# Query rotation on the tensor engine in place of a second, permuted load, in a two-layer hybrid attention kernel

## The edit

Before, each head loads its raw query twice: `qraw`, and `qturn`, the same rows with neighbouring blocks of 32 partitions exchanged, by four more transfers. VectorE forms `qturn * qw_turn * sin`, where `qw_turn` holds the turned and signed RMS weights, made once for each layer by a one-column matmul on PE and two copies. Afterwards `qturn`, `qw_turn` and what makes them are gone. PE multiplies the scaled query `qw` of the 512 latent tokens by the 128x128 matrix `rotate` (float32) into PSUM, just ahead of the sums of squares and under the same signal `q_rot`. VectorE multiplies the result in PSUM by `sin` after it has seen `q_rot`, adds, and only then signals `q_roped`, for which ScalarE's first step towards the RMS factor (`ln_exp`) now waits as well as PE's first scores.

```diff
--- before.py
+++ after.py
@@ -174,7 +174,7 @@
 prompt_taken prompt_turned prompt_back prompt_stored pt_copied pv_done gated conv_in conv_clear conv_u
 conv_sum conv_out gla_in gg_in aup_clear g_logit g_z g_neg g_ln g_scan g_mid g_clamp g_factors g_smallx g_qk
 g_carried g_turned g_tok g_att g_masked g_summed g_u g_state g_o g_osq  g_ovar g_oexp g_on g_scaled g_back g_out g_saved
-y_scaled y_out ones_set tables_in q_turn""".split()
+y_scaled y_out ones_set tables_in""".split()
 
 
 
@@ -274,12 +274,10 @@
             k_var, k_ln, k_r0 = (xf[:, KVH * i:KVH * (i + 1), :] for i in range(3))
             k_cos, k_sin, k_t1, k_t2 = (xf[:, i, 0:DEC] for i in (6, 7, 10, 11))
             k_sq, k_rs = xf[:, HEADS:HEADS + KVH, :], k_ln
-            k_qw = xf[:, 6, DEC:DEC + 1]
             ck, ckt = ps_("ck", [P, P]), ps_("ckt", [P, P])
             vals = ps_("vals", [P, TT + 1, P])
             newk = ps_("newk", [P, P])
             qraw, qw, qsq = ps_("qraw", [P, TOK]), ps_("qw", [P, TOK]), ps_("qsq", [P, TOK])
-            qturn, qw_turn = ps_("qturn", [P, DEC]), ps_("qw_turn", [P, 1])
             ag = ps_("ag", [P, TOK])
             t1, t2 = ps_("t1", [P, DEC]), ps_("t2", [P, DEC])
             qr = ps_("qr", [P, DEC])
@@ -304,7 +302,6 @@
 
         lr_ps = psO[:, AT:AT + TOK]
         k_ps, k_prompt_ps = psO[:, 512:512 + DEC], psT[:, 512:512 + KVH * SEQ]
-        qw_turn_ps = psT[:, 512 + KVH * SEQ:512 + KVH * SEQ + 1]
         latent_ps = [psP[m // 2][:, m % 2 * 512:m % 2 * 512 + DEC] for m in range(GROUP_T)]
         prompt_ps, turned_ps, sums_ps = psT[:, 0:GROUP_N], psT[:, 512:512 + GROUP_N], psO
 
@@ -446,12 +443,8 @@
                 for h in range(HEADS):
                     hd = h + l * HEADS
                     sp.wait_ge(s["q_sq"], hd + SEED)
-                    sp.wait_ge(s["q_scaled"], hd * 3 + SEED)
+                    sp.wait_ge(s["q_scaled"], hd + SEED)
                     sp.dma_start(qraw[:], proj_dram[h + T_AQ]).then_inc(s["q_in"], 16)
-                    sp.wait_ge(s["q_roped"], hd)
-                    for part in range(4):
-                        sp.dma_start(qturn[part * 32:(part + 1) * 32, :],
-                                     proj_dram[h + T_AQ][(part ^ 1) * 32:((part ^ 1) + 1) * 32, 0:DEC]).then_inc(s["q_in"], 16)
                     sp.wait_ge(s["gated"], hd + SEED)
                     sp.dma_start(ag[:], proj_dram[h + T_AG]).then_inc(s["ag_in"], 16)
                     if h + 1 < HEADS:
@@ -671,7 +664,6 @@
                     pe.wait_ge(s["prompt_back"], l * len(FRONT) + K_SUMS[0] // CHUNKS)
                     for g in range(KVH):
                         pe.matmul(k_prompt_ps[:, g * SEQ:(g + 1) * SEQ], ones[:], k_sq[:, g, DEC:TOK], start=True, stop=True)
-                    pe.matmul(qw_turn_ps, rotate[:], vecs[:, l, R_Q:R_Q + 1], start=True, stop=True)
                 else:
                     pe.wait_ge(s["k_var"], 3 * l + 2)
                 pe.matmul(k_ps, ones[:], k_sq[:, step, 0:DEC], start=True, stop=True).then_inc(s["k_stat"], 1)
@@ -852,7 +844,9 @@
                             project_quarter(0, 0, n)
                         else:
                             pe.wait_ge(s["lr_done"], 2 * l + 2)
+                        pe.wait_ge(s["q_scaled"], hd + 1 + SEED)
                         pe.wait_ge(s["gated"], hd + SEED)
+                        pe.matmul(psO[:, 0:DEC], rotate[:], qw[:, 0:DEC], start=True, stop=True)
                         pe.wait_ge(s["q_sq"], hd + 1 + SEED)
                         for i in range(TT):
                             mm = pe.matmul(psO[:, TOK + i:TOK + i + 1], qsq[:, i * P:(i + 1) * P], ones[:, 0:1],
@@ -1198,7 +1192,7 @@
                     hd0 = g * GROUP + l * HEADS
                     def query_square(hd):
 
-                        act.wait_ge(s["q_in"], hd * 80 + 80)
+                        act.wait_ge(s["q_in"], hd * 16 + 16)
                         act.wait_ge(s["q_rot"], hd + SEED)
                         act.activation(qsq[:], qraw[:], ACT.Square).then_inc(s["q_sq"], 1)
 
@@ -1225,7 +1219,7 @@
                         hd = h + hd0
                         if not squared:
                             query_square(hd)
-                        ln_exp(qv[:], qb[:], qa[:], "q_r", hd + 1, "q_exp")
+                        ln_exp(qv[:], qb[:], qa[:], "q_roped", hd + 1, "q_exp")
                         act.wait_ge(s["q_n"], hd * 4 + 4)
 
                         def prob(i):
@@ -1610,7 +1604,6 @@
                     dve.wait_ge(s["k_stat"], l * KVH + step + 1 + SEED)
                     dve.tensor_scalar(k_var[:, step, 0:DEC], k_ps, 1.0 / HD, EPS, ALU.mult, ALU.add).then_inc(s["k_var"], 1)
                     if step == 0:
-                        dve.tensor_copy(k_qw, qw_turn_ps)
                         dve.tensor_scalar(k_var[:, :, DEC:TOK], k_prompt_ps.rearrange("p (a t) -> p a t", t=SEQ),
                                           1.0 / HD, EPS, ALU.mult, ALU.add).then_inc(s["k_var"], 1)
 
@@ -1666,27 +1659,24 @@
 
                 fence(dve, FENCES * l + 1)
                 dve.wait_ge(s["tables_in"], 64 * l + 32)
-                dve.wait_ge(s["k_var"], 3 * l + 2)
-                dve.tensor_copy(qw_turn[:], k_qw).then_inc(s["q_turn"], 1)
-                dve.wait_ge(s["q_turn"], l + 1)
                 for g in range(KVH):
                     hd0 = g * GROUP + l * HEADS
 
                     def head_steps(h, last=False):
                         hd = h + hd0
                         n = g * GROUP + h + occ
-                        dve.wait_ge(s["q_in"], hd * 80 + 80)
+                        dve.wait_ge(s["q_in"], hd * 16 + 16)
                         dve.tensor_scalar(qw[:], qraw[:], vecs[:, l, R_Q:R_Q + 1], None, ALU.mult).then_inc(s["q_scaled"], 1)
-                        dve.scalar_tensor_tensor(t2[:], qturn[:], qw_turn[:], sin[:], ALU.mult, ALU.mult).then_inc(s["q_scaled"], 1)
-                        dve.wait_ge(s["q_scaled"], hd * 3 + 1 + SEED)
-                        dve.tensor_tensor(t1[:], qw[:, 0:DEC], cos[:], ALU.mult).then_inc(s["q_scaled"], 1)
-                        dve.wait_ge(s["q_scaled"], hd * 3 + 3 + SEED)
-                        dve.tensor_tensor(qr[:], t1[:], t2[:], ALU.add).then_inc(s["q_roped"], 1)
+                        dve.wait_ge(s["q_scaled"], hd + 1 + SEED)
+                        dve.tensor_tensor(t1[:], qw[:, 0:DEC], cos[:], ALU.mult).then_inc(s["q_r"], 1)
                         dve.wait_ge(s["lr_done"], 2 * l + 1)
                         split_quarter(1, 0, n, hd)
                         dve.wait_ge(s["q_rot"], hd + 1 + SEED)
+                        dve.tensor_tensor(t2[:], psO[:, 0:DEC], sin[:], ALU.mult).then_inc(s["q_r"], 1)
                         dve.tensor_scalar(qv[:], psO[:, TOK:TOK + TT], 1.0 / HD, EPS, ALU.mult, ALU.add)\
                             .then_inc(s["q_r"], 1)
+                        dve.wait_ge(s["q_r"], hd * 3 + 3)
+                        dve.tensor_tensor(qr[:], t1[:], t2[:], ALU.add).then_inc(s["q_roped"], 1)
                         split_quarter(1, 1, n, hd)
                         refine(inv[:], qv[:], qa[:], mx_[:], "q_exp", hd + 1, "q_n", hd * 4).then_inc(s["q_n"], 1)
                         dve.wait_ge(s["q_n"], hd * 4 + 3)
```

## The computation

```python
def rope_2d(x):                       # x: (b, t, heads, 128), t = 512 latent tokens
    row, col = pos // GRID_W, pos % GRID_W
    def rot(xh, p):                   # xh: one half of the head, 64 wide
        ang = p[:, None] * inv[None, :]
        x1, x2 = jnp.split(xh, 2, axis=-1)          # 32 and 32
        return jnp.concatenate([x1 * cos - x2 * sin, x1 * sin + x2 * cos], axis=-1)
    return jnp.concatenate([rot(xf[..., :64], row), rot(xf[..., 64:], col)], axis=-1)

def mixer_layer(x, mod, norm_w, w_in, q_norm_w, ..., w_out, ctx):
    xn = rmsnorm(x, norm_w) * (1.0 + scale) + shift
    proj = xn @ w_in
    q = rmsnorm(aq.reshape(b, t, 8, 128), q_norm_w)
    k = rmsnorm(ak.reshape(b, t, 2, 128), k_norm_w)
    if ctx is not None:               # latent tokens
        q, k = rope_2d(q), rope_2d(k)
        k_all = jnp.concatenate([k, k_ctx], axis=1)  # 512 + 128 keys
    out_a = block_attention(q, k_all, v_all) * jax.nn.silu(ag)
    ...
    x = x + gate * (jnp.concatenate([out_a, out_b, out_c], axis=-1) @ w_out)
```

## Baseline

| | |
|---|---|
| time, median of 3 runs | 2306.15 us (2305.76 to 2306.75) |
| profiled execution, its own time | 2306.15 us |
| its span in the profile | 2304.2 us |
| PE (matmul) busy | 2206.7 us, 96% of the span |
| DVE (VectorE) busy | 1307.1 us, 57% |
| ACT (ScalarE) busy | 660.3 us, 29% |
| DMA queue q1, share of 16 engines | 44.1% |
| chain that ended last, share of PE | 85% |
| mean granted TensorE clock | 0.985 |

### Its profile

One profiled execution on the slowest core, in us unless ns is written; L12 is line 12 of the kernel. 1 busy time (PEld: TensorE's weight loads), 2 busy tenths in 40 slices (PEclk: granted clock), 3 DMA queues, 4 the chain that ended last, 5 costly groups with the idle time before them and its releaser, 6 DMA issues.

```text
span 2304.2 us, 33169 instructions
## 1 busy us (share of the span) xinstructions
PE 2206.7 (96%) x12991; PEld 1917.7 (83%) x12991; DVE 1307.1 (57%) x2559; ACT 660.3 (29%) x1026; POOL 187.7 (8%) x128
## 2 busy tenths in 40 slices
PE   5999999999999999899969999999999999989996
PEld 3578888888889988889958888888888998888995
DVE  5377787984545546565467544565354554656534
ACT  4332222221332324342133222132133232434213
POOL 0000000000000000432331000000000000043131
PEclk9999999999999999999989999999999999999998
DMA  9988676764323325444434635454332332554443
GB/s 358 384 289 280 212 235 205 231 207 128 107 70 91 98 84 164 157 161 130 119 112 158 196 119 178 133 156 142 95 106 70 91 98 84 170 161 152 126 122 112
DMA packets 354636, 362.45 MB, mean 157 GB/s; under 512 B 17222, under 2 KB 259740, under 8 KB 353884
## 3 DMA queue, kind: packets, MB, share of 16 engines
q1 hardware_dynamic: 324400, 317.39, 44.1%
q10 hardware_dynamic: 30124, 43.51, 5.2%
HBM read 301.97 MB, written 58.88 MB: 157 GB/s over the span
## 4 chain that ended last, share of the span: by engine, by line
PE 85%; DMA 4%; ACT 3%; DVE 3%; issue 2%; POOL 1%; ACTq 0%; SPq 0%; POOLq 0%; DVEq 0%
PE psP L701 30%; PE psP L736 19%; PE psP L753 9%; PE psT L711 7%; PE psO L902 3%; PE psO L876 3%; PE psP L838 2%; PE psT L848 2%; PE psT L902 2%; PE psO L662 1%; DMA old<-x_scratch 1%; PE psO L765 1%; DMA proj_scratch<-stage 1%; DMA wmod<-in_w_mod_dram 1%; PE psO L858 1%
## 5 line engine op out<-in xcount | busy, mean ns | idle before, releaser
L701 PE MATMUL psP<-x_high,high 128*128 128x512 f32 x1024 | 410.2, 401 | 15.8 <-DVE x_low L1572 15.5
L701 PE MATMUL psP<-x_high,low 128*128 128x512 f32 x1024 | 400.5, 391 | 0.0
L701 PE MATMUL psP<-x_low,high 128*128 128x512 f32 x1024 | 400.1, 391 | 0.0
L1524 DVE SCALAR_TENSOR_TENSOR macc<-mraw,cond,macc 128x384 f32<-128x384 f32 (+1 forms) x960 | 390.1, 486 | 0.0
L1096 ACT ACTIVATE high<-raw 128x1024 fp32r<-128x1024 f32 x128 | 135.2, 1059 | 518.8 <-PE psT L711 509.3
L701 PEld LDWEIGHTS psP<-x_high,high 128*128 128x128 f32 x1024 | 193.1, 189 | 68.8 <-issue 27.1
L736 PE MATMUL psP<-x_high,high 128*128 128x320 f32 x1024 | 243.8, 319 | 0.5 <-issue 0.5
L736 PE MATMUL psP<-x_high,low 128*128 128x320 f32 x1024 | 233.4, 309 | 0.0
L736 PE MATMUL psP<-x_low,high 128*128 128x320 f32 x1024 | 232.9, 309 | 0.0
L701 PEld LDWEIGHTS psP<-x_high,low 128*128 128x128 f32 x1024 | 193.0, 188 | 41.8
L701 PEld LDWEIGHTS psP<-x_low,high 128*128 128x128 f32 x1024 | 193.3, 189 | 40.2 <-issue 1.9
(11 more groups left out here) (274 smaller groups left out, 3376.1 us busy)
## 6 DMA issues: line engine op xcount, KB each, us to landing
raw<-in_w_in_dram SPq DMA_DIRECT2D x128, 512.0 KB, 5.0
wmod<-in_w_mod_dram SPq DMA_DIRECT2D x32, 1024.0 KB, 9.8
mraw<-in_w_mod_dram SPq DMA_DIRECT2D x64, 512.0 KB, 4.5
mraw<-in_w_mod_dram SPq DMA_DIRECT2D x32, 1024.0 KB, 7.4
raw<-in_w_in_dram SPq DMA_DIRECT2D x32, 1024.0 KB, 5.9
raw<-in_w_out_dram SPq DMA_DIRECT2D x64, 512.0 KB, 4.5
old<-x_scratch SPq DMA_DIRECT2D x64, 320.0 KB, 3.0
proj_scratch<-stage ACTq DMA_DIRECT2D x64, 256.0 KB, 3.0
```

What stands on the lines that cost most here:

```text
L701: mm = pe.matmul(latent_ps[m], w[:, kk, cols], x[:, k, 0:DEC], start=(k == 0 and w is whole and x is x_high), stop=(k == KT - 1 and w is r ...
L1524: m = dve.scalar_tensor_tensor(acc[:, v, 0:width], mraw[hf][:, k, 0:width], c, acc[:, v, 0:width], ALU.mult, ALU.add)
```

## Timing with the edit

New time over old: 1.0053, so slower.

The changed kernel takes 2318.79 us (median of 5 runs, 2315.73 to 2319.82) against 2306.75 us for the kernel before, measured beside it (5 runs, 2305.76 to 2309.64). The ratio is 1.0053, 95% interval 1.0042 to 1.0065: slower by 12.0 us, with an interval of 9.7 to 15.0 us.

What follows compares the result with a forecast made beforehand. The prediction took TensorE to bound the attention stage. From 2306.15 us it added 13.8 us for sixteen matmuls and took off 0.3 us for removed ones, giving 2319.7 us, between 2316 and 2325.

Steps and rivals of the forecast that it cites:

- The bound: Attention stage: TensorE bounds it, with 0.0 us idle ahead of projection and score matmuls; VectorE, ScalarE and the load queue have slack.
- The price: TensorE, each head: one added float32 128x512 matmul costs 0.86 us, like the score matmul; sixteen heads make 13.8 us.
- The sum: Whole kernel: 2306.15 + 13.8 - 0.3 = 2319.7 us.
- two one-column matmuls: TensorE, whole run: their removal saves under half a microsecond, entered as 0.3 us.
- No new waits: TensorE, each head: about 1.6 us of VectorE work on the rotated query fits within a 3.59 us projection quarter.
- the start of the RMS factor: ScalarE, each head: some 2.3 us later than before, which should still be hidden by the projection quarter and the scores.
- The rival outcome: Load queue: four turned loads hold TensorE up unseen, 1.0 us a head; removal gives about 2303.5 us; chance of faster 0.03.

## Afterwards

### Why the prediction was right

**The main cause.** The change puts one float32 matmul of 128x512 for each of 16 heads on TensorE, which has hardly any slack in the attention stage, and takes nothing of weight off TensorE. With that matmul alone added to the kernel before, the time rose by 12.7 us (ratio 1.0056). With the changed kernel stripped of that matmul alone, the time was that of the kernel before (ratio 1.0002, 0.9993 to 1.0011). The whole change cost 12.0 us (2306.75 to 2318.79 us).

**The bound.** The prediction said that TensorE bounds the attention stage, since its projection and score matmuls have no idle time ahead. That held but for one short wait in each layer, told below. What was added to TensorE came out at the end: 0.86 us a head for one matmul and 1.72 us for two, and with the matmul issued twice the whole kernel took 25.5 us more than the kernel before (2333.34 against 2307.84 us).

**The price.** The prediction took 0.86 us from the score matmul of the same shape and type, as the distance from its start to that of the next matmul. The new matmul takes 0.85 or 0.86 us in every head but the first of each layer. There it takes 0.96 or 0.97 us, but the sums behind it take 0.1 us less than they did before. The mean record of 592 ns would have been too low a price, and two records of 592 ns too high a one, since the two overlap. Per column this is 0.86 us / 512 = 1.68 ns, against 3.59 us / (24 x 320) = 0.47 ns for a rounded-float matmul of the projection, a factor of 3.6.

The Trainium skill (FP8 and Floating Point Precision, section TensorE Precision Notes) says that true float32 goes through the array in four passes. The measured factor of 3.6 is near that; no run here counts the passes.

**The sum was slightly high.** The prediction added sixteen times 0.86 us, 13.8 us, and took off 0.3 us for two one-column matmuls that the change removes. In the trace of the kernel before, the next matmul starts 0.14 us after the one-column one, so the 0.3 us is of the right size. The two traces show 13.06 us more in the two attention stages (6.51 and 6.55), and the timed difference is 12.0 us with an interval of 9.7 to 15.0. The term that was sized too large is the price at the one place in each layer where the second key/value head takes over. The prediction read "0.0 us idle" for the large groups and took TensorE to be full everywhere. But at that place the kernel before waited ahead of the sums of squares. ScalarE squares the query there only after it has copied the turned keys and values and issued three transfers; in layer 0 the square ended at 736.17 us and the sums began at 736.32. The rotation stands ahead of that wait and covers it: the distance from the sums of the head before to the sums of this head grew by 0.57 us and not 0.86, and the next distance by 0.79, since the sums after the wait had also been longer (1.11 us against 1.03). The two make 0.36 of the 0.37 us by which that stage fell short of eight times 0.86 us. The rest of the difference between 13.06 and 12.0 us is inside the scatter of the runs.

**No new waits.** The prediction said that the rotated query, 1.6 us of VectorE work behind the sums, would be ready in the 3.59 us of the next projection quarter. In the head read it was ready 1.94 us before the scores began. The prediction put the start of the RMS factor some 2.3 us later and called that hidden. In the trace it starts 704.13 - 700.55 = 3.58 us after TensorE leaves the quarter ahead of the rotation, where it was 696.08 - 694.67 = 1.41 us after that quarter before, so 2.2 us later. The factor is finished 0.65 us before VectorE can use it. The first head of each layer has the smallest such margin, 0.21 us, and TensorE does not wait there either.

**The other side.** The rival outcome was that the four turned query loads of each head, which stand ahead of the weight loads in one queue, cost TensorE 1 us a head unseen; removing them would then have made the kernel faster. Without these loads and without the matmul the kernel took 2308.23 us against 2307.84 us for the kernel before, and the distance from one head's sums to the next head's was 40.60 us, the same as with the loads: they cost TensorE nothing.

### What to carry to other kernels

Here a load that was hidden behind TensorE was replaced by a matmul on TensorE, which had almost no idle time. That cost nearly the matmul's full price (12.0 of 13.8 us), and what it freed on engines and queues with slack paid nothing back. Price an instruction by the distance between starts of the same shape and type in the trace, not by a record's mean. Then look at each place where the new instruction will stand for a wait that it can cover: a group's idle column of 0.0 says nothing of the wait that stands ahead of the small instructions beside it.

### What the runs showed that was not expected

The start of the first attention stage differed between the five profiled executions, each of another kernel, by more than a quarter of the effect: 571.82 us in the kernel before and 572.67 us in the same with the matmul added, but 575.12 us in the changed kernel, 575.05 us in the same without the matmul and 573.05 us with two matmuls. The last three share one front stage and still differ by 2.07 us. Whether the change moved that start at all is not shown; the time of the kernel without the matmul leaves room for -1.6 to +2.5 us in all. The fifteen recorded executions of the changed kernel took from 2315.73 to 2323.87 us, and the profiled one, at 2322.89 us, is near the long end. So the spans of single profiles (16.8 us apart) overstate the change, while the distances from head to head that answer to each other in two kernels with the same work on TensorE differ by 0.03 us at most.
